# The inverse of the attention denominators: from VectorE's reciprocal to a power of -1 on GpSimd

**Trace summary.** How to read it: one execution, slowest core, us unless ns; L and a number is a source line. 1 busy time by engine, 2 the same in 40 slices (tenths; PEclk the granted TensorE clock), 3 DMA queues, 4 the chain that set the end, 5 groups by cost and what they waited for, 6 DMA issues and landing times.

```text
span 1324.2 us, 24291 instructions; the slowest of 8 cores (1317.9 to 1324.2 us)
## 1 busy us (share of the span) xinstructions
PE 1123.8 (85%) x7832; PEld 561.9 (42%) x7832; DVE 864.0 (65%) x1142; ACT 529.2 (40%) x700; POOL 229.9 (17%) x265
## 2 busy tenths in 40 slices
PE   4759999978999888799789897778888799999981
PEld 1425374525374535374435373333333344444430
DVE  1524685684764785845865855788888634666676
ACT  2125444534524543526245334657688321111100
POOL 3312312222312122312122310111000100000001
PEclk9879999989999989999989898879899899999996
DMA  9973231313231313130313113434120800211121
GB/s 163 197 116 91 74 81 39 82 44 74 82 73 33 80 50 85 65 83 25 86 50 59 59 43 51 66 58 82 21 34 1 182 25 17 73 72 65 64 92 67
DMA packets 43080, 92.94 MB, mean 70 GB/s; under 512 B 3920, under 2 KB 16848, under 8 KB 42960
## 3 DMA queue, kind: packets, MB, share of 16 engines
q0 software_dynamic: 25168, 36.00, 18.2%
q1 hardware_dynamic: 17792, 55.39, 12.2%
HBM read 118.99 MB, written 8.39 MB: 96 GB/s over the span
## 4 chain that ended last, share of the span: by engine, by line
PE 62%; DVE 15%; issue 11%; DMA 5%; ACT 5%; POOL 1%; DVEq 1%; ACTq 0%; POOLq 0%
PE pA L455 21%; PE pA L573 6%; PE pT L455 6%; DVE s_arena L849 4%; PE pT L573 3%; PE pSS L495 3%; DMA s_XT<-xT 2%; DMA s_wbf<-win 2%; DVE s_arena L819 2%; PE pSS L673 2%; PE pY L673 2%; PE pB L470 2%; PE pY L528 2%; PE pX L528 2%; DVE s_arena L942 2%
## 5 line engine op out<-in xcount | busy, mean ns | idle before, releaser
L455 PE MATMUL pA<-s_XT,s_wbf 128*128 128x512 bf16 (+1 forms) x1072 | 264.8, 394 | 52.2 <-DMA s_XT<-xT 27.0
L1085 POOL TENSOR_TENSOR s_arena<-s_arena 128x512 f32<-128x512 bf16 (+1 forms) x120 | 146.1, 1217 | 413.7 <-ACT s_arena L735 375.9
L455 PEld LDWEIGHTS pA<-s_XT,s_wbf 128*128 128x128 bf16 x1072 | 103.3, 102 | 188.6 <-issue 92.2
L709 ACT ACTIVATE s_arena<-pSS 128x1024 bf16<-128x1024 f32 x96 | 98.2, 1023 | 126.4 <-PE pSS L508 125.9
L455 PE MATMUL pT<-s_XT,s_wbf 128*128 128x512 bf16 x496 | 122.0, 390 | 6.1 <-DVE s_arena L881 6.1
L455 PE MATMUL pA<-s_XT 128*128 128x512 bf16 x512 | 117.9, 384 | 9.0 <-ACT s_arena L785 9.0
L819 DVE TENSOR_TENSOR s_arena<-pB,s_arena 128x512 f32<-128x512 f32 (+1 forms) x120 | 80.6, 672 | 63.8 <-PE pB L470 61.7
L832 DVE TENSOR_TENSOR s_arena<-s_arena 128x512 bf16<-128x512 f32 (+1 forms) x120 | 105.3, 878 | 19.8 <-DVE s_arena L819 17.6
L735 ACT ACTIVATE s_arena<-pA,s_cst 128x512 bf16<-128x512 f32 (+1 forms) x82 | 55.0, 670 | 131.4 <-PE pA L455 130.0
L573 PEld LDWEIGHTS pA<-s_wbf,s_XT 128*128 128x128 bf16 x1424 | 90.1, 128 | 9.2 <-issue 3.3
L573 PE MATMUL pA<-s_wbf,s_XT 128*128 128x128 bf16 x1424 | 92.8, 225 | 0.7 <-DVE s_arena L881 0.7
(11 more groups left out here) (177 smaller groups left out, 1815.1 us busy)
## 6 DMA issues: line engine op xcount, KB each, us to landing
s_arena<-tab SPq DMA_DIRECT2D x68, 512.0 KB, 3.4
s_wbf<-win POOLq DMA_DIRECT2D x64, 256.0 KB, 5.1
s_XT<-xT POOLq DMA_DIRECT2D x8, 1024.0 KB, 43.8
s_arena<-xres SPq DMA_DIRECT2D x16, 512.0 KB, 3.5
y<-s_arena SPq DMA_DIRECT2D x16, 512.0 KB, 2.6
s_XT<-win POOLq DMA_DIRECT2D x16, 256.0 KB, 6.6
s_arena<-wlp POOLq DMA_DIRECT2D x8, 256.0 KB, 6.6
s_arena<-wo POOLq DMA_DIRECT2D x8, 256.0 KB, 14.4
```

Of the source, the lines that this page charges most:

```text
L455: ins = pe.matmul(dst, lhsT=w[:, 128 * kc:128 * kc + 128], rhs=mov(kc), start=(kc == 0), stop=(kc == 7))
L709: act.activation(out=PP[step % 2], in_=pSS[:, 0:1024], func=AF.Exp, scale=0.125).then_inc(s_ex, 1)
L1085: pool.tensor_tensor(out=t1[rope % NT1][:, 0:cols], in0=kn[rope % NKN][:, 0:cols], in1=TB[p % NTB][:, c0:c0 + cols], op=ALU.mult).then_inc ...
```

**Timings so far.**

| What | Before |
|---|---|
| Time, median of 2 runs | 1324.5 us (1323.4 to 1325.59) |
| The profiled execution | 1325.74 us, span of its slowest core 1324.2 us |
| TensorE matmul busy | 1123.8 us (85%) |
| VectorE busy | 864.0 us (65%), 1142 instructions |
| ScalarE busy | 529.2 us (40%) |
| GpSimd busy | 229.9 us (17%), 265 instructions |
| The chain that ended last, by engine | PE 62%, DVE 15%, issue 11%, DMA 5%, ACT 5%, POOL 1% |
| The chain, share of the reciprocal (L849) | 4% |

**Computes.**

```python
outs, lses = [], []
for g, (window, dilation) in enumerate(DILATION_GROUPS):        # (128,1), (512,4), (2048,16)
    o_g, lse_g = dilated_band_attention(q[:, :, g], k[:, :, g], v[:, :, g], window, dilation)
    outs.append(o_g)
    lses.append(lse_g)
wts = jax.nn.softmax(jnp.stack(lses, axis=0), axis=0)
attn = jnp.sum(wts[..., None] * jnp.stack(outs, axis=0), axis=0)
attn = attn.reshape(B, S, ATTN_OUT_WIDTH).astype(dt) * jax.nn.silu(g_attn)
y_a = attn @ w_attn_proj[l]
```

**Change tried.** The reciprocal leaves `finish`. GpSimd computes the denominators to the power of -1 in place, with a constant column of -1 as the exponent, in a new function `inverse`, called once for each quarter. VectorE's part, a multiplication and a gating, now waits for that quarter's inverse (semaphore s_dv) and stands one step later in the order than its reciprocal did. For the last pair the four inverses stand among the weight loads that follow the attention. Counts of the semaphore s_fin fall from three a quarter to two.

```diff
+C_MONE = 139   # cst[:, C_MONE] = -1.0
...
-                    act.wait_ge(s_fin, 12 * (u // 3 - 1) + 3 * (c // 2) + 3)
+                    act.wait_ge(s_fin, 8 * (u // 3 - 1) + 2 * (c // 2) + 2)
...
             def finish(pair, q):
-                i = 12 * pair + 3 * q
-                x, y = ACC[:, 512 * q:512 * q + 512], ACC[:, 2048 + 512 * q:2560 + 512 * q]
                 sl = slice(512 * q, 512 * q + 512)
-                dve.wait_ge(s_acc, 16 * pair + 16)
-                dve.reciprocal(out=y, in_=y).then_inc(s_fin, 1)
+                x = ACC[:, sl]
+                i = 8 * pair + 2 * q
+                dve.wait_ge(s_dv, 4 * pair + q + 1)
+                dve.tensor_tensor(out=x, in0=x, in1=ACC[:, 2048 + 512 * q:2560 + 512 * q], op=ALU.mult).then_inc(s_fin, 1)
                 dve.wait_ge(s_fin, i + 1)
-                dve.tensor_tensor(out=x, in0=x, in1=y, op=ALU.mult).then_inc(s_fin, 1)
-                dve.wait_ge(s_fin, i + 2)
                 dve.wait_ge(s_sg, 4 * pair + 4)
                 dve.scalar_tensor_tensor(out=AGv[:, pair, sl], in0=x, scalar=0.5, in1=AGv[:, pair, sl], op0=ALU.mult,
                                          op1=ALU.mult).then_inc(s_fin, 1)
...
-                    if u % 3 == 2 and k == 8 and u < 11:
-                        finish(u // 3, 0)
-                    if u % 3 == 0 and u and k in (1, 3, 5):
-                        finish(u // 3 - 1, (k + 1) // 2)
+                    if u % 3 == 0 and u and k in (0, 2, 4, 6):
+                        finish(u // 3 - 1, k // 2)
...
+            def inverse(pair, q):
+                den = ACC[:, 2048 + 512 * q:2560 + 512 * q]
+                pool.wait_ge(s_acc, 16 * pair + 16)
+                pool.tensor_tensor(out=den, in0=den, in1=col(C_MONE).to_broadcast([128, 512]), op=ALU.pow).then_inc(s_dv, 1)
+
-            for e in SLOTS:
+            for e in EV:
                 kind = e[0]
+                if kind == "step":
+                    u, k = e[1], e[2]
+                    if u % 3 == 2 and k == 8 and u < 11:
+                        inverse(u // 3, 0)
+                    if u % 3 == 0 and u and k in (0, 2, 4):
+                        inverse(u // 3 - 1, k // 2 + 1)
+                if kind not in PEKINDS:
+                    continue
...
                     if i == 16:
-                        pool.wait_ge(s_fin, 48)
+                        pool.wait_ge(s_fin, 32)
...
             for i in range(nextl, len(LOADS)):
                 load(i)
+                if i == nextl + 5:
+                    for q in range(4):
+                        inverse(3, q)
```

More of the change, by code:

```diff
@@ L15 @@
 DILS = (1, 4, 16)
-C_BIN, C_CW, C_CB, C_BR, C_BI, C_LAM, C_FLAG, C_ONE, C_MHALF, NCST = 0, 72, 104, 112, 120, 128, 136, 137, 138, 140
+C_BIN, C_CW, C_CB, C_BR, C_BI, C_LAM, C_FLAG, C_ONE, C_MHALF, C_MONE, NCST = 0, 72, 104, 112, 120, 128, 136, 137, 138, 139, 140
 D_HBIN, D_HBR, D_HBI, D_HSC, D_SC1, D_FBU, D_TMP, NCST2 = 0, 72, 80, 88, 96, 104, 112, 128
@@ L333, in build @@
         s_acc = sem("s_acc")
+        s_dv = sem("s_dv")
         s_fin = sem("s_fin")
@@ L1225 @@
         cst[:, C_MHALF] = -0.5
+        cst[:, C_MONE] = -1.0
         cm, sm = _rope_tables(half * 2048)
```

**After the run.** Run time went up by 88.5%.

The changed kernel takes 2500.97 us against 1327.89 us for the kernel before on the same chips. The ratio is 1.8845, with a 95% interval of 1.8822 to 1.8868: the change costs 1173 us.

What follows compares the result with a forecast made beforehand. The prediction took VectorE to bound the kernel at the end of a pair of heads. It summed 1324 + 3 x 60 (three pair ends) + 50 (the last) to about 1550 us, range 1295 to 2050 us.

Steps and rivals of the forecast that it cites:

- an eighth of the one-column surplus for each column, 25 us a tile: GpSimd's power over 512 columns: each column pays an eighth of the about 390 ns surplus, some 25 us a tile.
- the bounds worked out, 1.6 to 200 us: GpSimd's power over a tile: 1.6 us if the surplus is paid once, 200 us if every column pays it.
- four inverses and seven products with their waits, some 110 us: GpSimd at a pair end: some 110 us against 47 us before, so 60 us lost at each of three.
- 50 us at the last pair: End of the last pair, where the four inverses stand together: about 50 us lost.
- GpSimd works in order, and products that TensorE soon needs stand behind the inverses: GpSimd's order at pair ends: products for the next unit's q and k stand between inverses; TensorE soon stops without them.
- 53.5 us of reciprocals on the path: VectorE's sixteen reciprocals at pair ends: 53.5 us, the most the change can remove from the path.
- some 30 us to come back if the power were short, so 1294 us: Rival: GpSimd's power takes under 5 us a tile, hides in idle time, about 1294 us; faster by over 2%: 0.16.
- the first pair's four reciprocals as standing back to back: VectorE at the first pair's end: four reciprocals, 3.35 us each, with little between them, from 259.07 to 306.34 us.

**Why the prediction had the direction right and the size wrong.**

The main cause of the slowdown is the length of the power on GpSimd: 82.0 us for 128 x 512. The sixteen take 1313.8 us, and the kernel's time rose by 1173 us. With a product in its place, all else as in the change, the kernel took 1285.2 us instead of 2501.0.

**The step that failed: an eighth of the one-column surplus for each column, 25 us a tile.** In the kernel before, a power over one column took 548 ns, some 390 ns more than a product's 155 ns beside its columns; the forecast took an eighth of that, 49 ns, for each further column. Measured over 128 and over 512 columns it is 158 ns a column, two fifths of the surplus. The tile is 82.0 us, 3.3 times the estimate. No row of the kernel before had a power over more than one column, and one column can't tell a cost of the instruction from a cost of the column; the bounds worked out, 1.6 to 200 us, were the honest answer. The upper end of the range, 2050 us, answers to a tile of some 55 us, so the range left out everything between 55 and 200 us that its own bounds allowed. The Trainium skill, "GPSIMD Engine Reference", section "Engine selection", says that GpSimd is about twice as slow as VectorE in elementwise additions, multiplications and maxima of two inputs. The traces agree roughly for products: 1.16 us for a rotary product and 1.41 us for a product in the power's place, against 0.69 us for VectorE's multiplication. A power on GpSimd took 24 times as long as VectorE's reciprocal.

**The step that held: four inverses and seven products with their waits, some 110 us (4 x 25 + 10) at the end of each of the first three pairs.** Put 82.0 for 25 and it says 338 us; the trace has 338.8 us at the first pair. Less the 47 us of before that is 291 us, and the three pair ends lost 288, 296 and 287 us. With the power over 128 columns (21.1 us) the same sum says 47 us, and 45, 52 and 41 us were lost. So there the way from the length of the instruction to the time of the kernel was right at both lengths.

**A second term was too small: 50 us at the last pair, half of what the four powers were taken to be.** The term stands without a working. Read as the four powers less 50 us, it says 328 - 50 = 278 us at the measured length; 304 us were lost. (Read as half of the four powers, it says 164 us.) With the short powers it says 34 us; 58 us were lost. So only some 25 us come off, at both lengths. The whole sum with 82.0 us, 1324 + 3 x 291 + 278 = 2475 us, lies 1% under the measured 2501, and the missing 26 us are this term's.

**The reason that it can't hide: GpSimd works in order, and products that TensorE soon needs stand behind the inverses.** This held. With eight powers of ones added whose result no engine used, and the reciprocal left to VectorE, the kernel took 1903.2 us against 1307.2 us without them: 596 us, 74.5 us for each power. The Trainium skill, "PSUM — Partial Sum Buffer", section "Engine vs sequencer instructions", says that GpSimd's queue is strictly first in, first out. The trace agrees, with products that waited ready until the end of an 82 us power. No other place in GpSimd's order would have saved the change: its busy time alone, 1541.5 us, is more than the 1327.9 us of the whole kernel before.

**The gain side: 53.5 us of reciprocals on the path, some 30 us to come back if the power were short, so 1294 us.** With a product in the power's place 43 us came back, 1285.2 us. That the two are close is luck, as half of the 43 us is not the reciprocal: with VectorE still taking it, but at the change's later place, the kernel took 1307.2 us, 21 us less than before, and taking it off VectorE gave 22 us more, less than the 30. The forecast had no term for the move in the order. It also read the first pair's four reciprocals as standing back to back: they are 13.4 of the 47.3 us, with 9 to 13 us of other work between one and the next.

**What to carry to other kernels.**

Before an operation goes to another engine, find its price per column there at two sizes; one row of a single column gives a fixed cost and a column's cost that can't be told apart, and the two ends here, 1.6 and 200 us, were over a hundredfold apart. An engine with much idle time can still have no room for a long instruction: what counts is how long the work behind it in its order can wait. Here that is some 6 us: against the kernel with a product in their place, the powers of 82.0 us cost 76.0 us each and those of 21.1 us cost 15.0 us each. And a move in the order that comes along with a change is worth a run by itself, as it held half of what the change could have gained.

**What the runs showed of the hardware.**

- A power on GpSimd costs 158 ns for each column of 128 partitions, and 82 us over 512. Powers of ones were as long (mean 82.14 us) as those of the denominators (82.12 us).
- VectorE's multiplication directly behind an inverse (L850) took 0.68 to 3.21 us, median 1.46, where the same multiplication took 0.69 us in the median before. The longest ran while GpSimd did a product and began the next power. What slowed it was not isolated. A power that is under way does not hold VectorE up: the second power of the last pair ran from 1804.1 to 1886.1 us, and beside its start L850 took 1.47 us, but 3 us later another operation of two such inputs took the usual 0.68 us.

```profile
1804.29 1.47 DVE L850 TENSOR_TENSOR s_arena<-s_arena 128x512 f32<-128x512 f32 x1 [87.38 <-POOL s_arena L1073]
...
1807.20 0.68 DVE L931 SCALAR_TENSOR_TENSOR s_arena<-s_arena 128x512 f32<-128x512 f32 x1
```
